# A transformer trunk with 32 experts: scratch zeroing moved, gathered rows transposed a pair ahead, filler products on TensorE

**Profile.** One profiled execution on the slowest core, in us unless ns is written; L12 is line 12 of the kernel. 1 busy time (PEld: TensorE's weight loads), 2 busy tenths in 40 slices (PEclk: granted clock), 3 DMA queues, 4 the chain that ended last, 5 costly groups with the idle time before them and its releaser, 6 DMA issues.

```text
span 684.0 us, 8108 instructions
## 1 busy us (share of the span) xinstructions
PE 608.0 (89%) x3014; PEld 372.2 (54%) x3014; DVE 303.2 (44%) x603; ACT 168.9 (25%) x368; POOL 91.1 (13%) x130
## 2 busy tenths in 40 slices
PE   3689889698999999999999963999998999998876
PEld 0254378576776667775388851544444444444433
DVE  0213989627635354415733448322323222328257
ACT  3004303004434343434210410121122121122110
POOL 2020223103830000000000002111111111100100
PEclk9788999879999999999999955899999999999998
DMA  8993375792303030315096391779999999999973
GB/s 305 402 359 111 124 284 209 277 403 88 124 1 124 0 124 1 124 49 197 0 368 273 122 384 57 296 310 422 419 421 419 421 421 422 420 419 421 398 317 125
DMA packets 41506, 173.76 MB, mean 254 GB/s; under 512 B 6332, under 2 KB 6348, under 8 KB 28672
## 3 DMA queue, kind: packets, MB, share of 16 engines
q1 hardware_dynamic: 34112, 159.40, 58.8%
q0 software_dynamic: 5680, 12.83, 5.3%
q10 hardware_dynamic: 1680, 1.08, 0.6%
HBM read 165.34 MB, written 15.73 MB: 265 GB/s over the span
## 4 chain that ended last, share of the span: by engine, by line
PE 69%; DMA 9%; DVE 8%; issue 7%; POOL 3%; ACT 2%; SPq 0%; ACTq 0%; DVEq 0%; POOLq 0%
PE bank L894 16%; PE bank L924 8%; PE bank L634 5%; PE bank L636 5%; PE bank L635 5%; PE bank L723 4%; DMA late<-in_w_in_dram 3%; DMA late<-in_w_ada_dram 3%; POOL ss L1834 3%; PE bank L879 3%; PE bank L736 2%; PE bank L907 2%; PE bank L802 2%; PE bank L803 2%; PE bank L804 2%
## 5 line engine op out<-in xcount | busy, mean ns | idle before, releaser
L894 PE MATMUL bank<-arena,hT 128*64 128x512 f32 x352 | 83.7, 618 | 11.6 <-ACT hT L1165 7.4
L634 PE MATMUL bank<-hT_high,w_in_parts 128*128 128x512 f32 x160 | 65.7, 411 | 2.1 <-DVE w_in_parts L1293 2.1
L636 PE MATMUL bank<-hT_high,w_in_parts 128*128 128x512 f32 x160 | 62.7, 392 | 0.0
L635 PE MATMUL bank<-hT_low,w_in_parts 128*128 128x512 f32 x160 | 62.4, 390 | 0.0
L894 PEld LDWEIGHTS bank<-arena,hT 128*64 128x64 f32 x352 | 25.5, 141 | 52.9 <-issue 47.5
L1174 ACT COPY probs<-bank 128x512 f32<-128x512 f32 x32 | 18.7, 585 | 115.6 <-PE bank L894 115.6
L1568 DVE TENSOR_SCALAR hT<-bank,ab 128x128 f32<-128x128 f32 x64 | 21.9, 404 | 57.1 <-PE bank L879 57.1
L924 PE MATMUL bank<-arena,g1b 128*64 128x512 f32 x176 | 41.6, 614 | 3.3 <-DVE g1b L1583 3.3
L894 PE MATMUL bank<-late,hT 128*64 128x512 f32 x160 | 36.5, 598 | 4.3 <-DVE hT L1568 2.5
L907 PEld LDWEIGHTS bank<-fold,probs 128*128 128x128 f32 x256 | 32.7, 196 | 13.7 <-issue 12.2
L1327 DVE TENSOR_REDUCE st<-bank 128x2 f32<-128x256 f32 (+3 forms) x16 | 13.2, 825 | 56.9 <-PE bank L660 56.8
(11 more groups left out here) (268 smaller groups left out, 1034.5 us busy)
## 6 DMA issues: line engine op xcount, KB each, us to landing
arena<-in_w_dram SPq DMA_DIRECT2D x66, 1024.0 KB, 19.2
late<-in_w_dram SPq DMA_DIRECT2D x30, 1024.0 KB, 20.4
arena<-in_w_ada_dram SPq DMA_DIRECT2D x6, 2048.0 KB, 12.0
late<-in_w_ada_dram SPq DMA_DIRECT2D x6, 2048.0 KB, 15.1
arena<-in_w_in_dram SPq DMA_DIRECT2D x4, 2048.0 KB, 17.5
late<-in_w_in_dram SPq DMA_DIRECT2D x4, 2048.0 KB, 11.8
y_scratch<-route POOLq DMA_DIRECT2D x1, 4096.0 KB, 18.4
late<-in_w_out_dram SPq DMA_DIRECT2D x2, 2048.0 KB, 7.7
```

The source lines that it names most:

```text
L634: mm(bank[:, b, :], wH[:, b, k, :], hH[:, k, :], start=k == 0, stop=False)
L635: mm(bank[:, b, :], wH[:, b, k, :], hL[:, k, :], start=False, stop=False)
L636: last = mm(bank[:, b, :], wL[:, b, k, :], hH[:, k, :], start=False, stop=k == 7)
L894: last = mm(bank[r, 2 + n % 2, :].rearrange("p (w f) -> p w f", w=2), xgT[:, k, SLOTS * (n % 2):SLOTS * (n % 2 + 1)], w13[s][:, :, k, :], ...
```

**Timings so far.**

| what | value |
|---|---|
| median of 3 runs | 682.83 us |
| the profiled execution | 685.8 us, span 684.0 us, mean granted clock 0.94 |
| TensorE matmul busy | 608.0 us (89%) |
| VectorE, ScalarE, GpSimd busy | 303.2, 168.9, 91.1 us |
| zeroing of the scratch | 4,096 KB, 18.4 us from issue to landing |
| TensorE's waits for modulated rows, 440 to 640 us | 7.5 us (ScalarE) and 5.0 us (VectorE) |
| chain of waits, whole span | PE 69%, DMA 9%, DVE 8%, issue 7% |

**Reference program.**

```python
mod = silu(c) @ W_ada + b_ada
sh1, sc1, g1, sh2, sc2, g2 = split(mod, 6)
h = rmsnorm(x, norm1) * (1 + sc1) + sh1
q, k, v, p_in, ga, gp = split(h @ w_in)
A = moba_attention(rmsnorm(q), rmsnorm(k), v) @ w_attn_up
B = pool_branch(p_in, w_pool, pool_scale)      # windows 2, 4, 8, 16
x = x + g1 * ((sigmoid(ga) * A + sigmoid(gp) * B) @ w_out)
h = rmsnorm(x, norm2) * (1 + sc2) + sh2
g = argmax(h @ w_router_g + b_g)                # group, softmax weight
e1, e2 = top2((h @ w_router_e + b_e)[group g])  # softmax over the two
for e in range(32):                             # F = 256
    y += combine[:, e] * ((silu(h @ w1[e]) * (h @ w3[e])) @ w2[e])
out = x + g2 * y
```

**Patch.**

1. GpSimd zeroes the row scratch behind the pooling windows and no longer before them.
2. `xgT` gets a second buffer, and the gathered rows `xg` two buffers for three. The transposes of pair 1 follow the `gate_up` of expert 1, those of pair 2 come in step 2, and from step 3 on those of pair (n + 3) / 2 in step n, a pair ahead of use.
3. `keep_warm` issues matmuls of constants into unused banks at six places.
4. `slot_sums(1)`, which stood behind expert 0, is split in three and set between the matmuls of `gate_up(1)`.
5. The expert loops are written out in full instead of with a hardware loop.

```diff
-        xg = carve(HT, 0, 3, D)
-        xgT = carve(HT, 3072, KT, P)
+        xg = carve(HT, 0, 2, D)
+        xgT = [carve(HT, 3072, KT, P), carve(HT, 2048, KT, P)]
...
+        ROWS_AT = {1: 1, 2: 2, **{n: (n + 3) // 2 for n in range(3, E - 4, 2)}}
...
-            with sp.Fori(1, TURNS) as turn:
-                for j in range(0, RING, 2):
-                    load_pair(HEAD + j, turn)
+            for e in range(RING + 2, E, 2):
+                load_pair(e)
...
+            def keep_warm(count, b, n=CH):
+
+                for _ in range(count):
+                    mm(bank[:, b, 0:n], ident[:, :], g2b[:, 0:n] if n > P else ones[:, 0:n], start=True, stop=True)
...
             ada_rows(1, 1)
             ada_columns(1)
+            keep_warm(6, 7, P)
             pe.wait_ge(ab1_ready, 1)
...
+            keep_warm(3, 7)
             h2_transposes(TT - 1)
             router(TT - 2)
             router(TT - 1)
+            keep_warm(6, 5)
...
+            keep_warm(2, 5)
             slot_sums(0)
+            keep_warm(7, 5)
...
-            def gather_transposes(n, turn):
+            def gather_transposes(q):
...
+                pe.wait_ge(xg_loaded[q % 2], 16 * (q // 2 + 1))
+                if q >= 1:
                     pe.wait_ge(xgT_ready, q)
                     pe.wait_ge(xgT_act, q)
...
                     last = mm(bank[r, 2 + n % 2, :].rearrange("p (w f) -> p w f", w=2),
-                              xgT[:, k, SLOTS * (n % 2):SLOTS * (n % 2 + 1)],
+                              xgT[n // 2 % 2][:, k, SLOTS * (n % 2):SLOTS * (n % 2 + 1)],
                               w13[s][:, :, k, :], start=k < 2, stop=k >= KT - 2)
+                    if n == 1 and k in (1, 3, 5):
+
+                        slot_sums(1, IDX_GROUPS[1][5 * (k // 2):5 * (k // 2) + 5])
                 last.then_inc(ab_done, 1)
...
-                if n == 0:
-                    slot_sums(1)
-                if n % 2 and n < E - 1:
-                    gather_transposes((n + 1) // 2, turn)
+                if n in ROWS_AT:
+                    gather_transposes(ROWS_AT[n])
...
             pe.wait_ge(idx_ready, 1)
-            gather_transposes(0, 0)
-            all_experts(pe, step, near_end=lambda: counts.append(overflow_count(pe)))
-            fold_halves(E - 1, 0)
+            gather_transposes(0)
+            keep_warm(2, 5)
+            all_experts(step, near_end=lambda: counts.append(overflow_count(pe)))
+            fold_halves(E - 1)
...
-            def modulate_gathered(n, turn):
+            def modulate_gathered(q):
...
-                if reached(n, turn, 1):
-                    act.wait_ge(ab_done, q * 2)
+                if q >= 2:
+                    act.wait_ge(ab_done, 2 * q - 2)
...
-            link(g.memset(route[:, 0:CH], 0.0))
-            pool.dma_start(y_d.rearrange("(p n) (h d) -> p (n h) d", p=P, h=2),
-                           route[:, 0:CH].unsqueeze(1).broadcast_to([P, 4 * T // P, CH])).then_inc(y_zeroed, 16)
             pool.wait_ge(ada_used, len(ADA))
             pool.dma_start(pw, w_pool.rearrange("l g c n -> (l c) g n")).then_inc(late_loaded, 16)
...
+            link(g.memset(route[:, 0:CH], 0.0))
+            pool.dma_start(y_d.rearrange("(p n) (h d) -> p (n h) d", p=P, h=2),
+                           route[:, 0:CH].unsqueeze(1).broadcast_to([P, 4 * T // P, CH])).then_inc(y_zeroed, 16)
...
-                    if q >= 3:
-                        pool.wait_ge(xt_ready, q - 2)
-                    gather(xg[:, q % 3, :], gidx[:, q:q + 1], xg_loaded[q % 3])
+                    if q >= 2:
+                        pool.wait_ge(xt_ready, q - 1)
+                    gather(xg[:, q % 2, :], gidx[:, q:q + 1], xg_loaded[q % 2])
```

More of the change, by code:

```diff
@@ L47 @@
 RING = 6
-HEAD = E % RING
-TURNS = E // RING
 OUT_OF_BOUNDS = 4096
@@ L213, in hybrid_trunk @@
         spreadT = nc.alloc_sbuf_tensor_at("slot_to_token", [P, LAST, TT, P], F32R, offset=hT_at + 4 * 1024)
-        iota_t = HT[:, 2048:2048 + T]
+        iota_t = HT[:, 0:T]
         sm = ones[:, :]
@@ L351, in hybrid_trunk @@
         w2_loaded = [sem(f"w2_loaded{i}") for i in range(RING)]
-        xg_loaded = [sem(f"xg_loaded{i}") for i in range(3)]
+        xg_loaded = [sem(f"xg_loaded{i}") for i in range(2)]
         xt_ready = sem("xt_ready")
@@ L419, in overflow_blocks, with all_experts @@
                     after()
[L421 to L431, removed]
+        def all_experts(step, before_last=None, near_end=None):
+            for n in range(E):
+                if n == E - RING and before_last:
+                    before_last()
                 if n == E - 1 and near_end:
                     near_end()
-                step(n, 0)
-        def reached(n, turn, m):
-            return n >= m if isinstance(turn, int) else True
+                step(n)
+        ROWS_AT = {1: 1, 2: 2, **{n: (n + 3) // 2 for n in range(3, E - 4, 2)}}
         xplace = MG.bitcast(BF16)[:, 0:2 * TT * SLOTS].rearrange("p (n s) -> p n s", s=SLOTS)
@@ L512, in load2, with load_pair @@
                 sp.dma_start(w2s[s].rearrange("p k n -> p (k n)"), w2_v[e]).then_inc(w2_loaded[s], 16)
-            def load_pair(n, turn):
-                e = n + turn * RING
+            def load_pair(e):
                 for j in range(2):
-                    sp.wait_ge(ab_done, e + (j + 1 - RING))
-                    load13(e + j, (n + j) % RING)
-                sp.wait_ge(y_done, turn * (RING // 2) + (n // 2 + 1 - RING // 2))
+                    sp.wait_ge(ab_done, e + j + 1 - RING)
+                    load13(e + j, (e + j) % RING)
+                sp.wait_ge(y_done, e // 2 + 1 - RING // 2)
                 for j in range(2):
-                    load2(e + j, (n + j) % RING)
+                    load2(e + j, (e + j) % RING)
             load13(0, 0)
@@ L846, in _, with slot_sums @@
             last.then_inc(rank_ready, 1)
-            def slot_sums(g):
+            def slot_sums(g, pairs=None):
                 pe.wait_ge(place_ready, g + 1)
-                for q in IDX_GROUPS[g]:
+                for q in pairs or IDX_GROUPS[g]:
                     for c, rhs in ((0, tokc[:, :, :]), (2, oh2b[:, :, 2 * q:2 * q + 2])):
@@ L865, in slot_sums @@
                                       start=t == 0, stop=t == TT - 1)
-                last.then_inc(idx_psum, 1)
+                if q == IDX_GROUPS[g][-1]:
+                    last.then_inc(idx_psum, 1)
+            keep_warm(2, 5)
             slot_sums(0)
-            def gather_transposes(n, turn):
-                q = n + turn * (RING // 2)
-                pe.wait_ge(xg_loaded[n % 3], turn * 16 + 16 * (n // 3 + 1))
-                if reached(n, turn, 1):
+            keep_warm(7, 5)
+            def gather_transposes(q):
+                pe.wait_ge(xg_loaded[q % 2], 16 * (q // 2 + 1))
+                if q >= 1:
                     pe.wait_ge(xgT_ready, q)
@@ L879, in gather_transposes, with gate_up @@
                     last = nc.tensor.transpose(bank[:, k // 4, P * (k % 4):P * (k % 4 + 1)],
-                                               xg[:, n % 3, k:D:KT], ident[:, :])
+                                               xg[:, q % 2, k:D:KT], ident[:, :])
                 last.then_inc(xt_ready, 1)
-            def gate_up(n, turn):
-                e, s = n + turn * RING, n % RING
-                pe.wait_ge(w13_loaded[s], turn * 32 + 32 * (n // RING + 1))
+            def gate_up(n):
+                s = n % RING
+                pe.wait_ge(w13_loaded[s], 32 * (n // RING + 1))
                 if n % 2 == 0:
[L888 to L891, removed]
+                    pe.wait_ge(xgT_ready, n // 2 + 1)
+                    pe.wait_ge(xgT_act, n // 2 + 1)
+                if n >= 2:
+                    pe.wait_ge(ab_drained, n - 1)
                 for k in range(KT):
@@ L894, in gate_up, with fold_halves @@
                     last = mm(bank[r, 2 + n % 2, :].rearrange("p (w f) -> p w f", w=2),
-                              xgT[:, k, SLOTS * (n % 2):SLOTS * (n % 2 + 1)],
+                              xgT[n // 2 % 2][:, k, SLOTS * (n % 2):SLOTS * (n % 2 + 1)],
                               w13[s][:, :, k, :], start=k < 2, stop=k >= KT - 2)
+                    if n == 1 and k in (1, 3, 5):
+                        slot_sums(1, IDX_GROUPS[1][5 * (k // 2):5 * (k // 2) + 5])
                 last.then_inc(ab_done, 1)
[L899 to L904, removed]
+            def fold_halves(n):
+                pe.wait_ge(ab_drained, n + 1)
+                if n >= 2:
+                    pe.wait_ge(hid_ready, n - 1)
                 for w in range(2):
@@ L909, in fold_halves, with down @@
                 last.then_inc(st_done, 1)
-            def down(n, turn):
-                q = n // 2 + turn * (RING // 2)
+            def down(n):
+                q = n // 2
                 slots = (n % RING, (n + 1) % RING)
-                pe.wait_ge(hid_ready, n + 2 + turn * RING)
+                pe.wait_ge(hid_ready, n + 2)
```

(83 more changed lines are left out.)

**Effect.** Run time stayed within half a per cent, down by 0.47%.

| what | value |
|---|---|
| after the change, median of 20 runs | 680.39 us (675.73 to 684.23) |
| before, 20 runs beside them | 683.65 us (679.89 to 687.93) |
| ratio | 0.9953, 95% interval 0.9932 to 0.9974 |
| the profiled execution after | 682.43 us, span 680.7 us, mean granted clock 0.955 (0.94 before) |

The kernel got 0.5% faster, about 3.3 us; forecast were 11.5 us.

What follows compares the result with a forecast made beforehand. Three places had different limits: a weight load's landing, TensorE at half clock, and nearly full DMA engines in the expert loop. Gains of 3 + 4.5 + 4 = 11.5 us gave 671.5 us, range 664 to 679.

Steps and rivals of the forecast that it cites:

- The zeroing: Around 131 us: with the 4 MB row-scratch zeroing moved to idle DMA time, a 21.22 us weight load lands earlier; 3 us gained.
- The fillers: From 400 to 430 us, at half clock: constant products in TensorE's gaps keep the clock up; 4 to 5 us gained.
- An overrun: Ahead of the expert loop: constant products outlasting their gaps where the clock is still low, subtracted within the 4 to 5 us.
- 1.9 us a product at half clock: Time of one constant product at 0.5 clock, taken from eight products in 8.93 us at 0.85.
- Both together: Ahead of the expert loop: 3 us from moving the zeroing plus 4.5 us from constant products, forecast 7.5 us.
- what starts the loop earlier passes whole: Time gained ahead of the expert loop reaches the end undiminished, since the loads start earlier too.
- The loop: Expert loop: transposing a pair ahead removes 12.5 us of waits; most turns into weight waits, 4 us passes.
- the tail: End of the kernel: with loads issued earlier at 440 to 455 us, one source of the 4 us gain.
- The other side: Half-clock constant products overrun their gaps, delayed slot sums postpone gathers, loop keeps its DMA pace: 686 us; slower 0.05.

**Why the prediction was right about the parts ahead of the loop and wrong about the loop.**

The main cause of the outcome: the expert loop is paced by the loads of 3 MB for each expert. The DMA engines are full from 460 to 640 us, at a share of 1.02 and 420 to 421 GB/s before and after. So the 11.8 us that TensorE gains in the loop (seen with the w2 loads cut to a quarter: 218.4 us to 206.6 us from the first expert's group to that of expert 30, the first of the last pair) are spent on weights: with whole loads the same way takes 217.9 us before and 219.7 us after. In the changed kernel TensorE waits there 9.6 us in all for weights, and two groups behind such waits run 2.9 and 1.7 us longer at a fallen clock. What remains is an earlier start: in the two profiled executions the first expert's group ends 6.0 us sooner, the way to expert 30 gives 1.8 us of it back, the rest of the kernel 0.9 us (37.0 for 36.1), and 3.3 us are left, of 684.0 us of span. The medians of 20 runs give the same 3.3 us.

- **The zeroing (forecast 3 us).** The forecast was that a weight load near 131 us lands earlier once the 4 MB of zeros are gone from beside it, and that TensorE gains only its few us of idle time. The load has left the chain. The gain can be read between two points of TensorE that enclose no filler: the last transposes of the queries and keys ahead of that load, at 122 us, and the second set of the router's row transposes. Before, then after:

```profile
122.29 0.66 PE L645 MATMUL bank<-ident,arena 128*128 128x128 f32 x4 [1.98 <-DVE arena L1311]
380.63 1.04 PE L813 MATMUL bank<-ident,hT 128*128 128x128 f32 x8
```

```profile
122.49 0.66 PE L635 MATMUL bank<-ident,arena 128*128 128x128 f32 x4 [2.01 <-DVE arena L1310]
378.25 1.04 PE L809 MATMUL bank<-ident,hT 128*128 128x128 f32 x8
```

  The distance is 258.3 us before and 255.8 us after. In the three traces with the zeroing in its old place it is 258.3 us each time, in the five with the zeroing moved 255.8 to 256.3 us: a gain of 2.0 to 2.6 us, a little under the forecast.
- **The fillers (forecast 4 to 5 us).** The forecast was that constant products in the gaps keep the clock, which had been half from 400 to 430 us. The granted clock there rose from 0.53 to 0.93, and the first group's 16 records took 3.67 us for 5.28. From the router's row transposes to the first load behind that group it took 49.4 us before and 45.7 us after, a gain of 3.7 us; over all traces it is 49.4 to 50.6 us without fillers and 44.2 to 45.9 us with them. An overrun was counted in and came twice: the six products behind the router took 8.22 us, while VectorE had the masks ready about 6.3 us after the router's end, so 1.9 us went back, and the three ahead of the last row transposes took 2.84 us in a gap of 1.37, 1.2 us more. The six of 128 columns at 48 us moved almost nothing: the group behind them took 6.88 us for 8.93, but they had delayed its start by 1.9 us. The forecast took the 8.93 us for a group at a clock of 0.85 and made 1.9 us a product at half clock of it; over that group the clock was 0.78, and at full clock the group took 6.88 us, so a product at half clock is about 1.7 us (an estimate: 6.88 / 8 x 2). By the Trainium skill, "TensorE: Matmul & The Clock Gate", section "HAM oscillation — how this bites in real kernels", a long enough wait for a load throttles TensorE again and the next tile starts cold. The trace agrees: behind the 3.4 us wait at expert 30 a group of 3.65 us took 6.67, and with four constant products in place of that wait it took 3.65 us again. Shorter waits went both ways: a group behind 1.8 us took 5.35 us, while before the change the one behind 1.75 us took 3.65.
- **Both together (forecast 7.5 us).** With the zeroing put back and the fillers taken out of the changed kernel the ratio to before goes from 0.9953 to 1.0064, 1.1% or 7.6 us, uncertain by some 2.4 us. Their sum was sized well, and the forecast that what starts the loop earlier passes whole held: between the profiled executions of these two kernels the first group ends 6.0 us sooner and expert 30 starts 7.9 us sooner.
- **The loop (forecast a gain of 4 us): the step that failed.** The prediction saw the full DMA engines and that landings grew from 8.9 to 27.6 us, and said that most of the gain would turn into waits. It then still counted 4 us for loads issued earlier while the DMA engines had room, and for the tail. Neither came. In the first 60 us behind the first group, where that room was, the weights' queue moved 19.6 MB for 20.0 before the change; and from expert 30's start to the end it took 37.0 us for 36.1: the group at its head, behind the wait for weights, ran 3.0 us longer, and with that group at full clock (four constant products ahead of it) the stretch took 34.6 us. By itself, without fillers and with the zeroing in its old place, the loop's part cost 4.4 us (ratio 1.0064, 1.0036 to 1.0092): from the first group to expert 30 it took 221.7 us for 217.9, and expert 30's group 5.05 us for 3.65. The forecast was off by 8 us, and this term, with its sign, is nearly all of it: 4 us forecast as a gain and 4.4 us lost by that run. By the two profiled executions of the whole change, where the fillers hold the clock at the loop's start, the loss is 2.7 us.
- **Why there was nothing to win.** A pair of experts is six loads of 1 MB, 6.29 MB in decimal units, and TensorE took a pair in 14.6 us. The queue of the weights delivered 11.39 MB in the 30 us from 485 us (11.41 after the change), 0.38 MB a us, so a pair needs 6.29 / 0.38 = 16.6 us. The loads were slower than TensorE even before the change; the ring of six experts gave them a lead, which was used up along the loop while the landing time grew, and it ran out at expert 30: a wait for weights of 1.7 us stood in the trace of before. With TensorE faster it ran out sooner: after the change the waits for weights stand at experts 20, 22, 26 and 30, the first at 562 us. The bytes say the same of the whole way to expert 30: it carries 81 MB in every trace with whole loads, which is 213 us at 0.38 MB a us, and its first 30 us, where the engines are not yet full, move 8.5 MB and not 11.4, which adds about 8 us. Together that is 221 us, an estimate that lies 3 us above the 217.9 us measured; from 605 us on the rate rises to 0.40 MB a us. With w2 cut to a quarter in the kernel before its time did not change (0.9978, 0.9945 to 1.001), since TensorE's own pace needs 218.4 us for the same way; with the same cut in the changed kernel it took 661.87 us (0.966, 0.9607 to 0.9713). Two limits met, and the change moved one. The lines that show it, bytes of the weights' queue from 485 to 515 us (packets, MB, share of 16 engines), before and after:

```profile
q1 hardware_dynamic: 1564, 11.39, 90.9%
```

```profile
q1 hardware_dynamic: 1565, 11.41, 91.3%
```

- **The transposes a pair ahead.** They did what they were made for: the 12.5 us of waits for rows between 440 and 640 us are gone. With them undone the kernel took 679.27 us (ratio 0.9915, 0.9881 to 0.9948), no slower than with them.
- **The other side (forecast 686 us, if fillers run at half clock and the split sums delay gathers).** The six fillers behind the router ran at a clock of 0.65, and the overruns stayed at 1.9 and 1.2 us, less than the fillers gained. The split sums held a load back for 7.3 us instead of 2.3, and putting them together again changed nothing that can be measured (679.47 us, ratio 0.9947, 0.9915 to 0.9979).
- **The ceiling.** The Trainium skill, "DMA: Bandwidth & Descriptors", section "Where 436 GB/s comes from", puts the ceiling of the ports between the DMA engines and SBUF at 435 GB/s. The trace agrees: the 420 to 421 GB/s, held for 180 us, lie just under it. The same section says that for loads from HBM to SBUF the HBM side binds, at about 358 GB/s a core. Here, with one core running, the weights alone came at 380 GB/s, so the measurement decides.

In part settled: where the loop's part by itself loses its 3.8 us on the way to expert 30. The loads of the second expert's group were issued 10.9 us after those of the first for 9.4 before the change, and the next two w2 loads 21.7 us after them for 19.3; in the first 60 us the weights' queue moved 18.8 MB for 20.0, and 1.2 MB are about 3 us at its rate. So most of the loss stands where the loads are released late while the DMA engines have room. Which edit releases them late is open. Neither the split sums nor the transposes ahead shows it when undone alone, and each of the two ratios is uncertain by 0.3%; that the loops are written out, and that the gathered rows have two buffers for three, was not tried by itself. The front of the kernel also moves by 2 to 4 us from one profiled execution to another, which is as much as most single parts are worth.

**What to carry to other kernels.**

Full DMA engines are a rate, so check it: divide the bytes that one step of the loop needs by what the queue delivers in the same stretch, and compare with the step's time. If the landing time of equal loads grows along a loop, the loads are losing a race against the engine, and what the engine gains there ends as a wait once their lead is used up, however many us of idle time a list of waits offers. The parts worth doing are those that start the loads earlier or make them smaller; and a wait for data on TensorE can cost more than its length: here groups of 3.65 us behind waits of 3.5, 3.4 and 1.8 us took 6.5, 6.7 and 5.35 us, while one behind 0.9 us and, before the change, one behind 1.75 us took no longer.

**What the runs showed of the hardware that was not expected.**

- Before the change the granted clock fell at about 394 us, from 1.00 (388 to 392 us) to 0.50 (396 to 400 us), from the level of 2.4 GHz to that of 1.2 GHz, with one idle time of 1.37 us ahead of it between the router's products of 36 columns. The same 16 records took 1.87 us ahead of it and 3.46 us behind it; with three constant products of 512 columns in place of the gap they took 1.87 us again, and 2.16 us the next time. The lines before the change:

```profile
390.11 1.87 PE L822 MATMUL bank<-wr,probs 128*128 128x36 f32 x16
393.69 1.90 PE L813 MATMUL bank<-ident,hT 128*128 128x128 f32 x8 [1.37 <-DVE hT L1465]
395.39 3.46 PE L822 MATMUL bank<-wr,probs 128*128 128x36 f32 x16
```

- Issuing a load takes longer when many loads are under way: from 541 us on most of the issuing instructions of the changed kernel took 2.1 to 7.5 us each, with a few of 0.43 us between them, where they had taken 0.33 to 0.43 us at 424 us. With the w2 loads cut to a quarter, where landings stay at 10 to 12 us, none between 455 and 620 us took over 1.2 us. That a full queue holds them back fits this and is not shown. The waits shown for that queue's semaphores miss it; the time stands in the issues.
